# RWKV block: low-rank products placed between key tiles four and five, and the receptance computed as three products of rounded parts

## The diff under test

- The weights are ordered key chunks 0 to 3, the four low-rank chunks, key chunks 4 to 7. TensorE runs the decay and rate products in alternation after key tile 3; the second low-rank step stands between the parts of key tile 4. The sums of squares are formed in two groups of four.
- The mixed inputs go to other buffers (a new one, MIXED, of 128x8x512) so that fewer of them wait. The decay scans all come ahead of the loop of the scaled keys; value tiles, casts and diagonal products are in another order.
- The receptance's eight tiles use `product`, three matmuls per part, with the input split into REC_HI (ScalarE) and REC_LO (VectorE) and the weights split by ScalarE and GpSimd. REC_HI lies where the residual X lies, so X is written to DRAM ahead of it and read back after the last receptance tile.
- VectorE solves twelve steps of the second half ahead of the receptance's loop and four in each turn.
- The program is made with a smaller scratch area for dynamic transfers (dynamic_dma_scratch_size=512), which gives room to MIXED.

```diff
-B_LORA = B_RWKV + KT
-B_V = B_LORA + C_LORA
+B_LORA = B_RWKV + RING
+B_V = B_RWKV + KT + C_LORA
...
-SPLIT_RUNS = ((B_LRU, C_LRU_IN), (B_LRU_OUT, C_LRU_OUT + C_TAIL), (B_RWO, C_RWO + C_TAIL))
+SPLIT_RUNS = ((B_LRU, C_LRU_IN), (B_LRU_OUT, C_LRU_OUT + C_TAIL), (B_R, KT), (B_RWO, C_RWO + C_TAIL))
...
+        MIXED = sb("MIXED", [P, KT, S])
...
-        MIX = [[T[:, n, :] for n in range(KT)], [SPARE[:, n, :] for n in range(KT)]]
+        MIX_K, MIX_W, MIX_A = SPARE, MIXED, T
+        MIX_G, MIX_V, MIX_R = Z[:, 16:24, :], MIXED, N
+        BONUS = MIXED
+        REC_HI, REC_LO = XL, NL
+        KSQ, GROWTH = Z[:, 24:28, :], Z[:, 26:28, :]
...
+        D4 = nc.dram_tensor("residual", (P, KT, S), F32).ap()
+        x_saved, x_back = x_in[1], x_in[2]
...
+            sp.wait_ge(used, B_R + KT)
+            sp.dma_start(X, D4).then_inc(x_back, 16)
...
-            for k in range(2, KT):
+            for k in range(2, 5):
                 for n in range(RING):
                     key_step(k, n)
+            for n in range(RING):
+                for k in range(5, KT):
+                    key_step(k, n)
             pe.wait_ge(mq, 8)
-            for n in range(RING, KT):
-                rkv_tile(B_RWKV, n, MIX[0])
             QL = B_LORA // RING
-            pe.wait_ge(mix, 2 * KT)
-            pe.wait_ge(rkv, 4 + RING + 1)
             arrived(QL, 0)
             for k in range(KT):
-                ins = mm(ps[0:HD, 4, :], ring[:, 0, k * HD:k * HD + HD], MIX[1][k], start=(k == 0), stop=(k == KT - 1))
-            ins.then_inc(lora, 1)
-            pe.wait_ge(mix, 3 * KT)
-            pe.wait_ge(rkv, 4 + RING + 2)
-            for k in range(KT):
-                ins = mm(ps[HD:P, 5, :], ring[:, 0, 512 + k * HD:512 + k * HD + HD], MIX[0][k], start=(k == 0), stop=(k == KT - 1))
-            ins.then_inc(used, 1)
-            pe.wait_ge(mix, 4 * KT)
-            pe.wait_ge(rkv, 4 + RING + 3)
+                pe.wait_ge(mix, 2 * KT + k + 1)
+                decay_in = mm(ps[0:HD, 4, :], ring[:, 0, k * HD:k * HD + HD], MIX_W[:, k, :], start=(k == 0), stop=(k == KT - 1))
+                rate_in = mm(ps[HD:P, 5, :], ring[:, 0, 512 + k * HD:512 + k * HD + HD], MIX_A[:, k, :], start=(k == 0), stop=(k == KT - 1))
+            decay_in.then_inc(lora, 1)
+            rate_in.then_inc(used, 1)
             arrived(QL, 1)
             for k in range(KT):
-                ins = mm(ps[:, 6, :], w(1, k), MIX[1][k], start=(k == 0), stop=(k == KT - 1))
+                pe.wait_ge(mix, 3 * KT + k + 1)
+                ins = mm(ps[:, 6, :], w(1, k), MIX_G[:, k, :], start=(k == 0), stop=(k == KT - 1))
             ins.then_inc(used, 1)
             pe.wait_ge(cst2_in, 16)
-            pe.wait_ge(rkv, 4 + KT)
-            for n in range(KT):
-                ins = head_sums(7, n, VH[n])
+            pe.wait_ge(rkv, 4 + RING)
+            for n in range(RING):
+                ins = head_sums(7, n, by_chunk(KSQ[:, n, :]))
             ins.then_inc(kk["sum"], 1)
-            arrived(QL, 2)
-            pe.wait_ge(la, 3)
 
             def lora_tiles(first, end):
 
...
-                    pe.wait_ge(rkv, KT + n + 1)
+                    pe.wait_ge(rkv, 4 + KT if 1 <= n < RING else KT + n + 1)
                     arrived(c // RING, c % RING)
                 for k in range(first, end):
-                    ins = mm(ps[:, c % 4, :], w(c % RING, k), MIX[0][k], start=(k == 0), stop=(k == KT - 1))
+                    ins = mm(ps[:, c % 4, :], w(c % RING, k), MIX_V[:, k, :], start=(k == 0), stop=(k == KT - 1))
                 if end == KT:
                     ins.then_inc(used, 1)
                 return ins
 
+            key_tile(4, 0, 3)
+            arrived(QL, 2)
+            pe.wait_ge(la, 3)
             lora_tiles(0, 3)
-            pe.wait_ge(mix, 5 * KT)
-            value_tile(0, 0, 3)
+            key_tile(4, 3, 5)
             lora_tiles(3, 5)
-            value_tile(0, 3, 5)
+            key_tile(4, 5, 6)
             lora_tiles(5, KT)
             pe.wait_ge(rw["g2"], 1)
-            value_tile(0, 5, 6).then_inc(used, 1)
-            value_tile(0, 6)
+            key_tile(4, 6, 7).then_inc(used, 1)
+            key_tile(4, 7)
             pe.wait_ge(lw, KT)
+            for n in range(5, KT):
+                key_tile(n)
+            pe.wait_ge(mix, 5 * KT)
+            value_tile(0, 0, 4)
+            pe.wait_ge(rkv, 4 + KT)
+            for n in range(RING, KT):
+                ins = head_sums(7, n, by_chunk(KSQ[:, n % RING, :]))
+            ins.then_inc(kk["sum"], 1)
+            value_tile(0, 4)
             pe.wait_ge(la, 3 + KT)
             pe.wait_ge(kk["root"], 2)
 
...
             value_tile(1)
             kk_cast(2)
             diagonal_grams(0)
+            value_tile(2, 0, 4)
             kk_cast(3)
-            value_tile(2)
+            diagonal_grams(1)
+            value_tile(2, 4)
+            kk_cast(4)
+            diagonal_grams(2)
             value_tile(3, 0, 4)
-            diagonal_grams(1)
-            kk_cast(4)
+            kk_cast(5)
+            diagonal_grams(3)
             value_tile(3, 4)
+            kk_cast(6)
+            diagonal_grams(4)
             value_tile(4, 0, 4)
-            diagonal_grams(2)
-            kk_cast(5)
+            kk_cast(7)
+            diagonal_grams(5)
             value_tile(4, 4)
-            diagonal_grams(3)
-            kk_cast(6)
+            diagonal_grams(6)
             value_tile(5, 0, 4)
-            diagonal_grams(4)
-            kk_cast(7)
+            diagonal_grams(7)
             value_tile(5, 4)
-            value_tile(6, 0, 4)
-            diagonal_grams(5)
-            value_tile(6, 4)
-            diagonal_grams(6)
+            value_tile(6)
             value_tile(7)
-            diagonal_grams(7)
-            pe.wait_ge(mix, 6 * KT)
+            pe.wait_ge(src_hi, HI0 + SRC["rec"] + KT)
+            pe.wait_ge(src_lo, SRC["rec"] + KT)
 
             def bonus(n):
                 pe.wait_ge(rw["prod"], n + 1)
...
-                    ins = mm(ps[:, c % 4, :], w(c % RING, k), MIX[1][k], start=(k == 0), stop=(k == KT - 1))
-                ins.then_inc(used, 1)
+                product(n_split(c), c % RING, c % 4, REC_HI, REC_LO)
                 if n >= 2:
...
-            for n in range(KT):
-                act.wait_ge(used, B_RWKV + n + 1)
-                o = ps[:, n, :]
+            act.wait_ge(mix, KT)
+            act.dma_start(D4, X).then_inc(x_saved, 16)
+
+            def key_copied(n):
+                act.wait_ge(used, B_RWKV + n + (C_LORA if n >= RING else 0) + 1)
+                o = ps[:, (0, 1, 2, 3, 0, 3, 1, 2)[n], :]
                 av(KH[n], by_chunk(o), ACT.Copy)
                 av(AR[:, 1, n, :], o, ACT.Copy, scale=par2("k_k", n, 1))
-                av(VH[n], by_chunk(o), ACT.Square, scale=par2("k_k", n, 1)).then_inc(rkv, 1)
-            act.wait_ge(landed[3], B_LORA // RING * 16 + 16)
-            av(G2W, ring[:, 3, :], ACT.Copy).then_inc(rw["g2"], 1)
+                if n == 0:
+                    act.wait_ge(keys_moved, 16)
+                if n == RING:
+                    act.wait_ge(kk["sum"], 1)
+                av(KSQ[:, n % RING, :], o, ACT.Square, scale=par2("k_k", n, 1)).then_inc(rkv, 1)
+
+            for n in range(RING):
+                key_copied(n)
             act.wait_ge(lora, 1)
             av(TW, ps[0:HD, 4, :], ACT.Tanh).then_inc(la, 1)
             act.wait_ge(used, B_LORA + 1)
             av(TA_, ps[HD:P, 5, :], ACT.Copy).then_inc(la, 1)
+            av(JUNK[:], par2("rms_eps"), ACT.Sigmoid)
             act.wait_ge(used, B_LORA + 2)
             av(TG, ps[:, 6, :], ACT.Sigmoid).then_inc(la, 1)
-            act.wait_ge(kk["sum"], 1)
-            av(ROWS, ps[:, 7, 0:P], ACT.Sqrt).then_inc(kk["root"], 1)
-            av(JUNK[:], par2("rms_eps"), ACT.Sigmoid)
-            act.wait_ge(mix, 6 * KT)
+            act.wait_ge(landed[3], B_LORA // RING * 16 + 16)
             for n in range(KT):
                 act.wait_ge(lora, 2 + n)
-                av(N[:, n, :], ps[:, 1 + n % 3, :], ACT.Sigmoid, bias=par2("w0", n, 1)).then_inc(lw, 1)
+                av(T[:, n, :], ps[:, 1 + n % 3, :], ACT.Sigmoid, bias=par2("w0", n, 1)).then_inc(lw, 1)
                 if n < KT - 1:
                     act.wait_ge(rw["lora_a"], n + 1)
                 else:
                     act.wait_ge(used, B_LORA + 3)
-                av(BH[n], by_chunk(ps[:, 4 + n % 3, :]), ACT.Sigmoid, bias=par2("a0", n, 1)).then_inc(la, 1)
+                av(VH[n], by_chunk(ps[:, 4 + n % 3, :]), ACT.Sigmoid, bias=par2("a0", n, 1)).then_inc(la, 1)
+                if n == 4:
+                    av(G2W, ring[:, 3, :], ACT.Copy).then_inc(rw["g2"], 1)
+            def rec_high(*tiles):
+                for n in tiles:
+                    act.wait_ge(mix, 5 * KT + n + 1)
+                    av(REC_HI[:, n, :], N[:, n, :], ACT.Copy).then_inc(src_hi, 1)
+
+            act.wait_ge(x_saved, 32)
+            key_copied(4)
```

(150 more changed lines are left out.)

4 lines of the change are left out of this document (removed).

## What the kernel has to compute

```python
xx = x_prev - x
r = (x + xx * mu[0]) @ w_rkv[0]
xw = x + xx * mu[1]
k = (x + xx * mu[2]) @ w_rkv[1]
v = (x + xx * mu[3]) @ w_rkv[2]
xa = x + xx * mu[4]
xg = x + xx * mu[5]
w_log = -softplus(-(w0 + tanh(xw @ w1) @ w2)) - 0.5
decay = exp(-exp(w_log))
a = sigmoid(a0 + (xa @ a1) @ a2)
g = sigmoid(xg @ g1) @ g2
kk = (k * k_k) per head, divided by its norm
k = k * (1.0 + (a - 1.0) * k_a)
# per head of 64: state = state * w_t + (state @ (-kk)) (kk * a) + v_t k_t;  y_t = state @ r_t
bonus = sum(r * k * r_k, per head) * v
out = ((group_norm(y) + bonus) * g) @ w_o
```

## Where the time went without the edit

| | before |
|---|---|
| median of 3 runs | 3505.91 us (3504.07 to 3507.83) |
| the profiled execution | 3503.7 us, span 3501.9 us |
| TensorE busy (PE) | 3462.5 us, 99% |
| VectorE, ScalarE, GpSimd busy | 1626.6, 1401.8, 1364.1 us |
| granted TensorE clock | full over the whole span |
| the chain that ended last, by engine | PE 92%, DVE 3%, ACT 1%, DMA 1%, issue 1% |

### Profiler output for the unedited kernel

How to read it: one execution, slowest core, us unless ns; L and a number is a source line. 1 busy time by engine, 2 the same in 40 slices (tenths; PEclk the granted TensorE clock), 3 DMA queues, 4 the chain that set the end, 5 groups by cost and what they waited for, 6 DMA issues and landing times.

```text
span 3501.9 us, 52456 instructions
## 1 busy us (share of the span) xinstructions
PE 3462.5 (99%) x19204; PEld 2693.6 (77%) x19204; DVE 1626.6 (46%) x2646; ACT 1401.8 (40%) x2817; POOL 1364.1 (39%) x1096
## 2 busy tenths in 40 slices
PE   9999999999999999999999999999999999999999
PEld 7877787888788777888887777788874477768887
DVE  2556666442334665754424743512245875434032
ACT  3345534332323554343325644533314344444232
POOL 4632244444455222544444152444400022424444
PEclk9999999999999999999999999999999999999999
DMA  4421122322234111222233332222232311313222
GB/s 149 123 82 52 52 85 92 98 98 101 97 100 131 49 59 61 97 87 98 98 103 103 102 102 68 90 96 96 96 106 87 91 40 50 101 56 103 97 98 87
DMA packets 104985, 313.23 MB, mean 89 GB/s; under 512 B 26976, under 2 KB 31200, under 8 KB 104160
## 3 DMA queue, kind: packets, MB, share of 16 engines
q1 hardware_dynamic: 88672, 298.38, 25.7%
q10 hardware_dynamic: 16128, 12.28, 1.4%
HBM read 302.23 MB, written 5.24 MB: 88 GB/s over the span
## 4 chain that ended last, share of the span: by engine, by line
PE 92%; DVE 3%; ACT 1%; DMA 1%; issue 1%; DVEq 1%; POOL 0%; SPq 0%; POOLq 0%; ACTq 0%
PE ps L557 24%; PE ps L559 24%; PE ps L558 24%; PE ps L729 2%; PE ps L995 2%; PE ps L747 1%; PE ps L598 1%; PE ps L593 1%; PE ps L1277 1%; PE ps L772 1%; PE ps L594 1%; DMA ring<-in_weights 1%; PE ps L1065 1%; PE ps L1099 1%; PE ps L1194 1%
## 5 line engine op out<-in xcount | busy, mean ns | idle before, releaser
L3157 POOL TENSOR_TENSOR ring_r<-ring,rounded_r 128x512 fp32r<-128x512 f32 x497 | 657.9, 1324 | 1785.1 <-ACT rounded_r L1540 1777.1
L557 PE MATMUL ps<-source_hi,rounded_r 128*128 128x512 f32 x2360 | 936.8, 397 | 3.5 <-DVE Y_lo L3094 1.9
L558 PE MATMUL ps<-source_hi,ring_r 128*128 128x512 f32 x2360 | 920.1, 390 | 0.0
L1540 ACT ACTIVATE rounded_r<-ring 128x512 fp32r<-128x512 f32 x504 | 317.9, 631 | 1299.6 <-PE ps L559 1165.0
L3159 POOL TENSOR_TENSOR ring_r<-ring,rounded_r 128x512 fp32r<-128x512 f32 x497 | 689.7, 1388 | 0.0
L559 PE MATMUL ps<-X_lo,rounded_r 128*128 128x512 f32 x1456 | 568.7, 391 | 0.0
L557 PEld LDWEIGHTS ps<-source_hi,rounded_r 128*128 128x128 f32 x2360 | 444.1, 188 | 105.1 <-issue 10.2
L558 PEld LDWEIGHTS ps<-source_hi,ring_r 128*128 128x128 f32 x2360 | 444.3, 188 | 88.9 <-issue 1.9
L559 PEld LDWEIGHTS ps<-X_lo,rounded_r 128*128 128x128 f32 x1456 | 274.0, 188 | 58.4
L1541 ACT ACTIVATE rounded_r<-ring 128x512 fp32r<-128x512 f32 x504 | 311.2, 618 | 0.0
L559 PE MATMUL ps<-N_lo,rounded_r 128*128 128x512 f32 x696 | 271.0, 389 | 0.0
(11 more groups left out here) (527 smaller groups left out, 5509.0 us busy)
## 6 DMA issues: line engine op xcount, KB each, us to landing
ring<-in_weights SPq DMA_DIRECT2D x556, 512.0 KB, 3.3
X<-in_x SPq DMA_DIRECT2D x4, 512.0 KB, 6.5
PAIR<-Z ACTq DMA_DIRECT2D x32, 64.0 KB
ring<-in_weights SPq DMA_DIRECT2D x16, 128.0 KB, 2.5
SWAP<-Z ACTq DMA_DIRECT2D x4, 256.0 KB, 5.9
MEM<-in_mem ACTq DMA_DIRECT2D x1, 1024.0 KB, 4.9
mem_keys<-Z ACTq DMA_DIRECT2D x1, 1024.0 KB, 3.9
diag_in<-Y ACTq DMA_DIRECT2D x8, 128.0 KB, 2.3
```

Of the source, the lines that this page charges most:

```text
L557: mm(o, lh, rh, start=start, stop=False)
L558: mm(o, ll, rh, start=False, stop=False)
L1540: av(RH[:, j, FRONT], ring[:, j, FRONT], ACT.Copy).then_inc(w_hi_half, 1)
L3157: nc.gpsimd.tensor_tensor(RL[:, j, FRONT], ring[:, j, FRONT], RH[:, j, FRONT].bitcast(F32), ALU.subtract).then_inc(w_lo_half, 1)
```

## On the chip

The kernel needs nearly the same time, 0.14% more.

The changed kernel takes 3510.7 us (3508.45 to 3514.19, 20 runs) against 3505.49 us before (median of 20 executions too); the ratio is 1.0014, with a 95% interval of 1.0008 to 1.0019. So it is 5 us slower, where 11 us less were forecast. The profiled execution took 3508.67 us, its span is 3506.9 us.

The account below looks back on a forecast made before the run. TensorE bounds the stretch before the recurrence and gets some 19 us shorter (12, 6 to 7 and 1), but the second solved half becomes the limit, leaving 10 to 13 us: 3494.5 us, range 3488 to 3503.

Parts of the forecast that it names:

- A receptance tile takes 5.4 us instead of 7.0 us on TensorE: Receptance on TensorE: 24 rounded products a tile, eight tiles 43.5 us instead of about 56, about 12 us off.
- The two thin low-rank products overlap in alternation and save 6 to 7 us: TensorE's two thin low-rank products, now one after the other, write different output halves and should overlap: 6 to 7 us.
- The second solved half is the limit, and the solves start 11 to 13 us earlier: Second recurrence unit needs this half; first solve starts near 2727 to 2729 instead of 2740.25; path gives 10 to 13 us.
- The two solves keep their length: VectorE's two triangular solves, with the interleaved receptance steps, take as long as before, so their earlier start is kept.
- The transfers keep their length: Transfers on the path to the second unit take as long as before; the second half's last load takes 2.66 us.
- Saving the residual, the eight subtractions on VectorE and the rounding fall into gaps: The residual's saving, VectorE's eight subtractions and ScalarE's rounding for the receptance fit into gaps; no time was added.
- TensorE's path gets 19 us shorter: First key tile to first recurrence unit: 12 us receptance, 6 to 7 us low-rank, 1 us earlier weights; some 19 us.
- The strongest way to a slower kernel, 3513 us: Receptance weights rounded late behind ScalarE's last diagonal copy; TensorE stands still 10 us, added work delays solves; slower 0.05.

## Review

### Why the prediction was wrong

**The cause.** The changed kernel is 5 us slower (3510.7 against 3505.5 us) because the receptance's three products need the remainders of the rounded weights, GpSimd forms them in 16 subtractions of 128x512, and these fall on the two triangular solves of VectorE, on whose end the second unit of the recurrence waits. A solve operation that meets a subtraction takes 1.2 to 1.5 us instead of 0.2 to 0.4 us: 15 of 124 do, the sum of all 124 rises from 44.3 to 58.0 us, and the solves take 76.9 instead of 65.4 us from first to last. With the subtractions cut to 8 columns each (TensorE takes the rounded weights in place of the remainder), and nothing else of the schedule changed, the kernel took 3500.0 us. With 16 such subtractions on dead data added to the kernel before, it took 3523.4 us, 17.5 us more.

This is what the Trainium skill says on the page "SBUF — State Buffer", section "Who interferes with whom": an operation of VectorE with two inputs in SBUF and a GpSimd operation that reads SBUF share one read interface, and the loser blocks for the whole instruction. The traces agree: a solve operation of 0.42 us becomes one of 1.33 us beside a subtraction of 1.39 us.

**Step by step.**

- *A receptance tile takes 5.4 us instead of 7.0 us on TensorE: right.* Tile and bonus product together are 6.35 us apart, and were 7.7 us apart.
- *The two thin low-rank products overlap in alternation and save 6 to 7 us: right.* Their records start 0.01 us apart, and the next products start 7.0 us after the pair began.
- *The second solved half is the limit, and the solves start 11 to 13 us earlier: right.* Counted from the first key product, the first solve operation is at 130.1 us, and was at 140.9.
- *The two solves keep their length: wrong, and this decides.* From first to last they are 11.6 us longer, which takes all of the 10.8 us of the earlier start. I had put GpSimd's subtractions into the sum only as something TensorE might wait for, at 1.3 us each, and not as something that holds VectorE.
- *The transfers keep their length: nearly.* From the write of the second half to the triangle it is 15.5 us, and was 15.4. But the write leaves 2.1 us after the last solve operation (2807.0 to 2809.1), and left at once before: ScalarE has it in its queue behind a bias step that waits for VectorE. So the second unit's triangle on GpSimd, which waits for this half, is 10.8 us earlier by the start and 11.6 and 2.1 us later by the rest, in all 2.9 us later after the first key product (224.7 against 221.8). The last 1.1 of the 4.0 us by which the profiled span grows behind the first key product come after the triangle; TensorE's granted clock is 0.71 from 2829 to 2840 us, behind a wait of 4.5 us, where the kernel before has 1.00.
- *Saving the residual, the eight subtractions on VectorE and the rounding fall into gaps: not shown for the residual.* With the subtractions of GpSimd cut, the triangle was 11.6 us earlier than before and the kernel only 5.5 us faster: TensorE stood still for 1.5 us in the first units, with nothing in the profile that it waited for, and the granted clock was 0.51 over the 7 us from 2822 us. The 2 MB of the residual are read back just ahead of that, and neither the kernel before nor the changed kernel with a plain receptance, which do not read it back, shows this. The sum had no term for this; that the reading back is its cause was not tried.
- *TensorE's path gets 19 us shorter: wrong, it got 1 us shorter.* It reaches the transposes of the first unit 214.6 us after the first key product, and did so after 215.6. Two waits and the slow clock behind them ate the rest. One is the 5.2 us behind ScalarE, which holds its queue for a write to DRAM to land; half a value tile after it is at the lower of the two clock levels (1.2 instead of 2.4 GHz) for most of its length and takes 5.6 instead of 3.7 us. The other is the 6.4 us for the first bonus product, which waits for the stretched solves, and again has slow products behind it (granted clock 0.53 from 2777 to 2784 us). Before, the clock is full from 2700 to 2850 us. The first wait is independent of the subtractions: with the receptance left plain, the rest of the change took 3507.4 us, as good as nothing gained (1.0005 of before, interval 0.9995 to 1.0015). With ScalarE's loads moved behind its next copy that became 3499.6 us.
- *The strongest way to a slower kernel, 3513 us, was a late start of the rounding, with the added work delaying the solves: half of it happened.* The rounding was not late: ScalarE was 15 us earlier with its last diagonal copy (2739.68 against 2754.61 us in the two traces), and the receptance began 156.5 us after the first key product, against 155.4. But the solves were delayed by the added work, by the stretching above, for which that sentence gave no mechanism and no price.

**The order of the solves** was not it: with the old order of the second solve alone put back the kernel took 3511.5 us, though TensorE's 6.4 us wait for the first bonus product became two of 3.4 and 1.1 us.

**What makes up the miss of 16.2 us.** The subtractions are 10.7 us of it. With them cut, ScalarE's loads moved and its write of the second half put one step earlier, the kernel took 3494.6 us, where 3494.5 us had been forecast. That it meets the forecast to 0.1 us is luck: its triangle is 15.0 us earlier than before where 10 to 13 us had been forecast for this path, and 4.1 us of that are lost again in the first units, with a standstill of TensorE of 2.7 us and a granted clock of 0.52 from 2813 to 2820 us. That kernel does without the weights' remainders, so it shows where the time went and is no version to use.

### What to carry to other kernels

Before work is given to an idle GpSimd, look at which VectorE operations it will run beside: where those read two tensors in SBUF and lie on the path, reckon for each GpSimd operation that reads SBUF its own length minus that of one VectorE operation (here 0.9 us, fifteen times). A saving on the busiest engine is worth only what the second longest path allows, and each in-order queue must be read for waits on a transfer that stand ahead of work another engine needs. When two paths end within a few microseconds of each other, cut both before judging either.

### What was unexpected of the hardware

- The cost is nearly one-sided: 14 of the 16 subtractions of GpSimd took 1.29 to 1.45 us, the other two 1.54 and 1.74 us, against means of 1.32 and 1.39 us for the two lines of the subtraction over the whole kernel, while VectorE's operation went from 0.42 to 1.33 us.
- A VectorE operation that takes one of its two inputs from PSUM was not stretched: the product of a receptance tile with the decay at 2783.52 us lasted 0.69 us beside a subtraction from 2783.06 us, the same as in the kernel before (0.69 us at 2814.00 us, with GpSimd idle).

```profile
2783.52 0.69 DVE L3061 TENSOR_TENSOR AR<-ps,T 128x512 f32<-128x512 f32 x1
```

```profile
2783.06 1.54 POOL L3222 TENSOR_TENSOR ring_r<-ring,rounded_r 128x512 fp32r<-128x512 f32 x1 [8.12 <-ACT rounded_r L1560]
```

- A standstill can cost more than itself: behind the one of 5.2 us the granted clock is 0.64 of full from 2728 to 2735 us, and half a value tile took 5.6 us. Where the standstill was 1.7 us, the half tile behind it took 3.70 us. But in the first units, where TensorE has small gaps besides, one of 1.5 us stood ahead of a stretch at 0.51.
